# x by whole token tiles, per-tile opening groups, and another order of the modulation pieces

### What does this kernel compute?

```python
mod = jax.nn.silu(c) @ w_ada[l] + b_ada[l]              # (B, 6D)
sh1, sc1, g1, sh2, sc2, g2 = [m[:, None, :] for m in jnp.split(mod, N_MOD, axis=-1)]
h = rmsnorm(x, norm_mix[l]) * (1 + sc1) + sh1
if l % 2 == 0:
    proj = h @ w_in0[e]                                   # (B, L, D_PROJ0)
    a, xin, bg, cg = jnp.split(proj, [D_POOL, D_POOL + D_SCONV, D_POOL + 2 * D_SCONV], axis=-1)
    ya, npool = pool_mixer(a, pool_prev[e], start_pos, w_pool[e], s_pool[e])
    yc, nconv = causal_dwconv(cg * xin, sconv_prev[e], sconv_w[e], sconv_b[e])
    mix = jnp.concatenate([ya, bg * yc], axis=-1) @ w_out0[e]
else:
    ...
x = x + g1 * mix
h = rmsnorm(x, norm_ffn[l]) * (1 + sc2) + sh2
up, nffn = causal_dwconv(h @ ffn_up[l], ffn_prev[l], ffn_conv_w[l], ffn_conv_b[l])
ga, va = jnp.split(up, 2, axis=-1)
x = x + g2 * ((jax.nn.gelu(ga) * va) @ ffn_down[l])
```

### What was edited?

The input x is laid out by token tiles in DRAM and in SBUF, so that a tile of 512 tokens is one load with 16 KB in a row for each partition, and the sample tokens get a tensor of their own. The squares of all three tiles of stream A come first, then two modulation portions, the sums and the reciprocal roots of all tiles, the other two portions, and the scaling tile by tile. The first two pooling groups run their first token tile, then their second, then the sample tile. In the first stage the background is six empty steps, the norm of B and four modulation pieces in place of twelve; the other eight pieces go to the early list of the second stage. In the norm of stream A inside a stage, the sample tile is scaled first. The limit of nine pieces in flight at the start is gone. `pump` is also called between the two token tiles of a projection, and once more for each head in the second layer's mixer.

```diff
@@ -159,7 +159,7 @@
 
-    xp_d = din("xp", [128, 8, SEQ])
+    xp_d = din("xp", [4, 128, 8, 512])
     xs_d = din("xs", [128, 8, 128])
...
@@ -194,8 +194,9 @@
 
-    xa_t = sb("xa", [128, 8, 1152])
-    xb_t = sb("xb", [128, 8, 1024])
+    xa_t = sb("xa", [128, 2, 8, 512])
+    xs_t = sb("xs_t", [128, 8, 128])
+    xb_t = sb("xb", [128, 2, 8, 512])
     ha_t = sb("ha", [128, 8, 1152], BF16)
...
@@ -293,6 +294,9 @@
 
+    def xseg(st, k, c0, n):
+        return st.x[:, c0 // 512, k, c0 % 512:c0 % 512 + n]
+
     def xK(st, k, *tis):
...
@@ -378,8 +382,10 @@
 
-    def h_main(st, slot, mm, pr, tis=(0, 1)):
+    def h_main(st, slot, mm, pr, tis=(0, 1), mid=None):
         for ti in tis:
+            if ti == 1 and mid is not None:
+                mid()
             gemm(PP[pr][:, ti * 512:(ti + 1) * 512], PK(pr, ti), hterms(st, slot, mm, ti * 512, 512),
...
@@ -505,7 +511,7 @@
                     for k in (k0, k0 + 1):
-                        stt(bg_t[:, k % 4, :], st.x[:, k, off:off + 512], modp(sc + k), rst(ti), ALU.mult, ALU.mult,
+                        stt(bg_t[:, k % 4, :], xseg(st, k, off, 512), modp(sc + k), rst(ti), ALU.mult, ALU.mult,
                             xK(st, k, ti) + [("rstd", ti), ("mod", sc + k)], [("bg", k % 4)])
...
@@ -551,26 +557,16 @@
         yield from g_stats(st)
-        for ti in range(3 if st.samp else 2):
+        for ti in ((2, 0, 1) if st.samp else (0, 1)):
             yield from g_apply(st, ti, which)
...
 
-    def g_mix(*gens):
-        gens = list(gens)
-        while gens:
-            for g in list(gens):
-                try:
-                    next(g)
-                    yield
-                except StopIteration:
-                    gens.remove(g)
-
-    def g_seq(gens):
-        for g in gens:
-            yield from g
+    def g_idle(n):
+        for _ in range(n):
+            yield
 
...
@@ -633,7 +629,8 @@
     def residual(st, m, pr, gate):
-        stt(st.x[:, m, 0:1024], PP[pr][:, :], modp(gate + m), st.x[:, m, 0:1024], ALU.mult, ALU.add,
+        stt(st.x[:, :, m, :], PP[pr][:, :].rearrange("p (t n) -> p t n", n=512), modp(gate + m), st.x[:, :, m, :],
+            ALU.mult, ALU.add,
             PK(pr) + xK(st, m, 0, 1) + [("mod", gate + m)], xK(st, m, 0, 1))
...
@@ -730,17 +727,27 @@
                 pcopy(E[ei][:, 0:15], cpool_t[:, g, :], [("cpool", g)], EK(ei, 0, 1))
 
+        pre_pr = {}
+
         def P_S1(g):
             ei = g % 3
...
                 slots["a"] = W.get(("in0", g // 2))
             sl = slots["a"]
-            pr = newpair()
+            opening = st.i == 0 and g < 2
+            if opening and g == 0:
+                for g_ in range(2):
+                    pre_pr[g_] = newpair()
+                    h_main(st, sl, g_, pre_pr[g_], (0,))
+            pr = pre_pr[g] if opening else newpair()
+            if opening:
+                h_main(st, sl, g % 2, pr, (1,))
             if st.samp:
                 h_samp(st, sl, g % 2)
                 a, k = exts[g % 2]
                 act(ap3(a, 23)[:, :, 15:23], v3(pS[:, 0:128]), AF.Copy, [SK], k)
-            h_main(st, sl, g % 2, pr)
+            if not opening:
+                h_main(st, sl, g % 2, pr, mid=pump)
             if g % 2 == 1:
                 W.free(sl)
...
@@ -820,21 +827,21 @@
                 act(E[2][:, 1024:1152], pS[:, 0:128], AF.Copy, [SK], EK(2, 2))
-            h_main(st, slots["x"], mm, prx)
+            h_main(st, slots["x"], mm, prx, mid=pump)
             act(E[2][:, 0:1024], PP[prx][:, :], AF.Copy, PK(prx), EK(2, 0, 1))
...
                 tt(esamp(ei)[:, :, 2:10], v3(pS[:, 0:128]), v3(E[2][:, 1024:1152]), ALU.mult, [SK] + EK(2, 2), EK(ei, 2))
-            h_main(st, slots["c"], mm, prc)
+            h_main(st, slots["c"], mm, prc, mid=pump)
             tt(E[ei][:, 2:1026], PP[prc][:, :], E[2][:, 0:1024], ALU.mult, PK(prc) + EK(2, 0, 1), EK(ei, 1))
...
                 act(bgt[:, 1024:1152], pS[:, 0:128], AF.Copy, [SK], bgk)
-            h_main(st, slots["b"], mm, prb)
+            h_main(st, slots["b"], mm, prb, mid=pump)
             act(bgt[:, 0:1024], PP[prb][:, :], AF.Copy, PK(prb), bgk)
...
@@ -1009,6 +1016,7 @@
                 V_S3(nblk - 1)
+            pump()
             if hd > 0 and st.samp:
...
@@ -1215,20 +1223,21 @@
 
+    def load_x(st, ti, reads=()):
+        load(st.x[:, ti, :, :], xp_d[2 * st.i + ti], [("x", st.i, k, ti) for k in range(8)], reads)
+
     def setup():
...
         load(par_t[:, :], par_d[:, :], ["par"])
-        for k in range(8):
-            load(xa_t[:, k, 0:512], xp_d[:, k, 0:512], xK(A_, k, 0))
-        load(xa_t[:, :, 1024:1152], xs_d[:, :, :], [("x", 0, k, 2) for k in range(8)])
+        load_x(A_, 0)
+        load(xs_t[:, :, :], xs_d[:, :, :], [("x", 0, k, 2) for k in range(8)])
+        load_x(A_, 1)
         for g in range(2):
...
             pset(E[g][:, 0:15], 0.0, EK(g, 0, 1))
-        for k in range(8):
-            load(xa_t[:, k, 512:1024], xp_d[:, k, 512:1024], xK(A_, k, 1))
         pset(ones_bf[:, :], 1.0, ["ones"])
...
@@ -1243,41 +1252,33 @@
         fst.clear()
         fst["n"] = 0
-        W.limit = 9
         W.tick()
         setup()
         sq_main(A_, 0, range(8))
+        sq_samp(A_)
+        sq_main(A_, 1, range(8))
         ada = ada_gens(0, 0, 8)
-        for g in ada[:3]:
+        for g in ada[:2]:
             run(g)
             W.tick()
-        sums(A_, 0)
-        rstd_pow(0, 4)
-        run(ada[3])
-        bcast(0)
-        rcopy(0)
+        for ti in range(3):
+            sums(A_, ti)
+        rstd_pow(0, 9)
+        for ti in range(3):
+            bcast(ti)
+            rcopy(ti)
+        for g in ada[2:]:
+            run(g)
+            W.tick()
         run(g_apply(A_, 0, 0))
-        sq_main(A_, 1, range(8))
-        sq_samp(A_)
-        sums(A_, 1)
-        sums(A_, 2)
-        rstd_pow(4, 5)
-        W.limit = 10 ** 6
-        W.tick()
-        bcast(1)
-        rcopy(1)
-        bcast(2)
-        rcopy(2)
         run(g_apply(A_, 1, 0))
         run(g_apply(A_, 2, 0))
-        for k in range(8):
-            load(xb_t[:, k, 0:512], xp_d[:, k, 1024:1536], xK(B_, k, 0), reads=[("mod", 15)])
-        for k in range(8):
-            load(xb_t[:, k, 512:1024], xp_d[:, k, 1536:2048], xK(B_, k, 1), reads=[("mod", 15)])
-        bg_stage("m0A", [], ada_gens(0, 8, 14) + [g_mix(g_norm(B_, 0))] + ada_gens(0, 14, 20), True)
+        for ti in range(2):
+            load_x(B_, ti, [("mod", 15)])
+        bg_stage("m0A", [], [g_idle(6)] + norm_gens(B_, 0) + ada_gens(0, 8, 12), True)
         mixer0(A_)
         bg_end()
-        bg_stage("m0B", [], norm_gens(A_, 1), False)
+        bg_stage("m0B", ada_gens(0, 12, 20), norm_gens(A_, 1), False)
         mixer0(B_)
         bg_end()
...
@@ -1373,7 +1374,7 @@
         sl = slice(16 * i, 16 * i + 16)
-        xp = x_prompt[i].T.reshape(8, 128, SEQ).transpose(1, 0, 2)
+        xp = x_prompt[i].T.reshape(8, 128, 4, 512).transpose(2, 1, 0, 3)
         xs = x_sample[sl].reshape(128, D).T.reshape(8, 128, 128).transpose(1, 0, 2)
```

More of the change, by code:

```diff
@@ L312, in reset @@
             self.later = []
-            self.limit = 10 ** 6
         def get(self, spec):
@@ L339, in tick @@
             self.later = []
-            while self.issued < min(len(self.specs), self.limit) and None in self.busy:
+            while self.issued < len(self.specs) and None in self.busy:
                 s = self.busy.index(None)
@@ L467, in sq_main @@
         for k in ks:
-            act(st.h[:, k, off:off + 512], st.x[:, k, off:off + 512], AF.Square, xK(st, k, ti), hK(st, k, ti),
+            act(st.h[:, k, off:off + 512], xseg(st, k, off, 512), AF.Square, xK(st, k, ti), hK(st, k, ti),
                 scale=1.0 / 32)
     def sq_samp(st):
-        act(st.h[:, :, 1024:1152], st.x[:, :, 1024:1152], AF.Square, [("x", 0, k, 2) for k in range(8)],
+        act(st.h[:, :, 1024:1152], xs_t[:, :, :], AF.Square, [("x", 0, k, 2) for k in range(8)],
             [("h", 0, k, 2) for k in range(8)], scale=1.0 / 32)
@@ L516, in g_apply @@
         else:
-            tt(bgs_v, st.x[:, :, 1024:1152], rst(2).unsqueeze(1).to_broadcast([128, 8, 128]), ALU.mult,
+            tt(bgs_v, xs_t[:, :, :], rst(2).unsqueeze(1).to_broadcast([128, 8, 128]), ALU.mult,
                [("x", 0, k, 2) for k in range(8)] + [("rstd", 2)], bgk01)
@@ L590, in fin_one @@
         o, ks = stage_slot()
-        stt(o[:, 0:n], st.x[:, k, c0:c0 + n], par(P_NFIN + k), rs_ap, ALU.mult, ALU.mult,
+        stt(o[:, 0:n], xseg(st, k, c0, n), par(P_NFIN + k), rs_ap, ALU.mult, ALU.mult,
             xK(st, k, c0 // 512) + rkeys + ["par"], ks)
@@ L643, in residual_samp @@
            [SK, ("mod", gate + m), ("mod", gate + m + 1)], ["tms"])
-        xv = st.x[:, m:m + 2, 1024:1152].rearrange("p m (b s) -> p m b s", s=8)
+        xv = xs_t[:, m:m + 2, :].rearrange("p m (b s) -> p m b s", s=8)
         ks = xK(st, m, 2) + xK(st, m + 1, 2)
@@ L1199, in ffn @@
                      [("w", slots[m // 2])], [slotK(s, c0, n) for s in js])
```

(2 more changed lines are left out.)

### Where does the old version spend its time?

The page is one execution under the profiler, slowest core; times in us unless marked ns, Lnnn a source line. Parts: engine busy times, 40 slices in busy tenths (PEclk is TensorE's granted clock), DMA queues, the critical chain, the costliest instruction groups (busy, mean ns, idle before and its releaser), DMA issues.

```text
span 1605.1 us, 26628 instructions; the slowest of 8 cores (1590.0 to 1605.1 us)
## 1 busy us (share of the span) xinstructions
PE 1447.7 (90%) x9294; PEld 759.8 (47%) x9294; DVE 1028.4 (64%) x1027; ACT 803.8 (50%) x986; POOL 291.0 (18%) x677
## 2 busy tenths in 40 slices
PE   1368899799999999999997998899999999999997
PEld 0234444354554545454354665544454544444445
DVE  0336464756759777857864533466866977676986
ACT  1445124545647563846553623454746664564462
POOL 1110111112111122222212110111111111221220
PEclk9979999999999999999998999999999999999998
DMA  9983643498645769444433453445554544444633
GB/s 174 238 151 61 115 75 58 79 158 148 111 91 98 125 110 148 80 73 68 77 63 64 87 91 52 79 86 91 99 86 90 90 88 76 69 77 94 158 51 106
DMA packets 74471, 157.97 MB, mean 98 GB/s; under 512 B 8674, under 2 KB 36834, under 8 KB 74340
## 3 DMA queue, kind: packets, MB, share of 16 engines
q0 software_dynamic: 33984, 120.34, 45.6%
q1 hardware_dynamic: 40356, 35.94, 8.0%
HBM read 258.71 MB, written 17.85 MB: 172 GB/s over the span
## 4 chain that ended last, share of the span: by engine, by line
PE 70%; DVE 9%; ACT 8%; issue 5%; DMA 4%; SPq 3%; POOL 1%; DVEq 0%; ACTq 0%; POOLq 0%
PE pp L375 63%; PE pS L375 4%; DVE Y L394 3%; SPq L407 3%; PE pN L375 2%; ACT Y L391 2%; ACT E L391 2%; DMA E<-stf 2%; ACT ha L391 2%; DMA o_pool_s<-R 2%; ACT hb L391 1%; DVE bg L394 1%; DVE R L398 1%; DVE bg L398 1%; DVE xb L394 1%
## 5 line engine op out<-in xcount | busy, mean ns | idle before, releaser
L394 DVE SCALAR_TENSOR_TENSOR Y<-E,par_t,Y 128x1184 f32<-128x1184 f32 (+1 forms) x368 | 502.0, 1366 | 273.2 <-ACT Y L391 246.4
L375 PE MATMUL pp<-ha,wsl 128*128 128x512 bf16 (+1 forms) x1840 | 428.2, 385 | 3.1 <-DVE xa L394 3.1
L375 PE MATMUL pp<-R,wsl 128*128 128x512 bf16 (+1 forms) x1928 | 423.1, 376 | 0.9 <-ACT E L391 0.5
L375 PE MATMUL pp<-hb,wsl 128*128 128x512 bf16 x1792 | 402.2, 384 | 7.4 <-DVE xb L394 6.3
L391 ACT ACTIVATE E<-pp 128x1024 f32<-128x1024 f32 x192 | 196.4, 1023 | 333.3 <-PE pp L375 318.1
L375 PEld LDWEIGHTS pp<-R,wsl 128*128 128x128 bf16 x1928 | 187.1, 98 | 211.2 <-issue 3.7
L375 PEld LDWEIGHTS pp<-hb,wsl 128*128 128x128 bf16 x1792 | 176.6, 99 | 222.8 <-issue 20.2
L375 PEld LDWEIGHTS pp<-ha,wsl 128*128 128x128 bf16 x1840 | 178.2, 100 | 197.8 <-issue 18.6
L391 ACT ACTIVATE Y<-E,par_t 128x1184 f32<-128x1184 f32 (+1 forms) x184 | 240.8, 1310 | 35.2 <-DVE R L398 17.5
L398 DVE TENSOR_TENSOR R<-Y 128x1184 bf16<-128x1184 f32 (+1 forms) x86 | 112.1, 1304 | 5.3 <-ACT Y L391 4.9
L391 ACT ACTIVATE Y<-Y 128x1184 f32<-128x1184 f32 (+1 forms) x88 | 97.9, 1112 | 17.9 <-DVE Y L394 17.6
(11 more groups left out here) (106 smaller groups left out, 998.0 us busy)
## 6 DMA issues: line engine op xcount, KB each, us to landing
wsl<-ffn_up POOLq DMA_DIRECT2D x88, 512.0 KB, 5.8
wsl<-w_ada POOLq DMA_DIRECT2D x48, 512.0 KB, 7.3
wsl<-ffn_down POOLq DMA_DIRECT2D x32, 448.0 KB, 5.2
wsl<-w_in POOLq DMA_DIRECT2D x16, 512.0 KB, 8.1
wsl<-w_out POOLq DMA_DIRECT2D x16, 512.0 KB, 7.0
wsl<-ffn_down POOLq DMA_DIRECT2D x16, 512.0 KB, 5.6
wsl<-w_uv POOLq DMA_DIRECT2D x16, 512.0 KB, 6.2
E<-stf SPq DMA_DIRECT2D x88, 80.0 KB, 3.8
```

Of the source, the lines that this page charges most:

```text
L375: add("pe", lambda e, l=l, r=r, i=i: e.matmul(out_ap, lhsT=l, rhs=r, start=(start and i == 0), stop=(stop and i == n - 1)), reads=rk, writ ...
L394: add("dve", lambda e: e.scalar_tensor_tensor(out=out, in0=in0, scalar=scalar, in1=in1, op0=op0, op1=op1), reads=reads, writes=writes)
```

### How long did it take before?

| | before |
|---|---|
| time, median of 3 runs | 1602.04 us (1601.56 to 1606.31) |
| profiled execution, its own time | 1606.64 us |
| its span, slowest core (7) | 1605.1 us |
| spans of the 8 cores | 1590.0 to 1605.1 us |
| PE busy | 1447.7 us, 90% |
| DVE busy | 1028.4 us, 64% |
| ACT busy | 803.8 us, 50% |
| chain that ended last | PE 70%, DVE 9%, ACT 8%, issue 5%, DMA 4%, SPq 3% |

### What did the forecast say?

The prediction took the kernel's opening to be bound by loading: 1602 us, less 21 for the earlier carried state, plus 1 for the eight moved pieces, gave 1582 us, 8 times in 10 between 1570 and 1594 us.

### Faster or slower?

Run time went down by 0.96%.

| | before | after |
|---|---|---|
| time, median | 1602.82 us (4 runs) | 1587.61 us (4 runs) |
| ratio, 95% interval | | 0.9904 [0.9881, 0.9926] |
| profiled execution, its own time | 1606.64 us | 1590.76 us |
| its span, slowest core | 1605.1 us (core 7) | 1589.2 us (core 4) |
| spans of the 8 cores | 1590.0 to 1605.1 us | 1572.6 to 1589.2 us |

A forecast was written before the change was run, and what follows sets the result against it.

The forecast's parts named there:

- The opening is bound by loading, and matmuls start near 55 us: First 100 us: DMA engines full; first matmul needs 13.5 MB, about 53 us, so matmuls start near 55 us, 20 us sooner.
- The carried state lands near 90 us, 21 us sooner: Group 3 in the opening: its carried state, still behind 4 MB of stream B, lands near 90 us instead of 111.6 us.
- The lead stays: From 160 to 240 us TensorE is busy 72 of 80 us, so the lead stays, less 1 us for eight moved pieces.
- The pumps count as zero: The middle pumps, between the token tiles of a projection, were counted as zero gain.
- The new layout of the residual as zero: The new layout of the residual was counted as zero gain.
- The way to a slower kernel: Stream B's 2 MB loads stall ScalarE, state loads queue, moved pieces delay next stage's norm: 1609 us; slower 0.06.

### Why the time is near the forecast, and which terms were wrong

**The main cause.** The kernel went from 1602.8 to 1587.6 us (ratio 0.9904) for two reasons. One is a single added `pump()` for each head of the second layer's mixer: alone in the kernel before it made a ratio of 0.9936 [0.9910, 0.9962], about 10 us, and taken out of the changed kernel it raised the ratio to 0.9965. The other is the opening together with the place of the modulation pieces. By large loads of x and the new order, the first pooling group is evicted at 66.5 us in place of 81.4 us, and of these 15.0 us the median core still has 7.6 us ahead of the second layer. With the old order put back the ratio was 0.9954 [0.9933, 0.9975], with x in loads of 256 KB 0.9982 [0.9945, 1.0019]. This lead needs the eight modulation pieces out of the first stage: with them behind the norm of stream B the ratio was 1.0007 [0.9983, 1.0031], and with the background of both stages exactly as before the median core lost about 10 us again, so that no more stayed than the pump brings alone.

**The opening is bound by loading, and matmuls start near 55 us: right.** The forecast read this from a DMA share of 0.99 in the first 100 us and from the bytes that the first matmul needs. They start at 52.4 us. What makes it possible is not the order alone: with small loads of x in the new order, the last squares ran at 51.56 us and the first eviction came at 85.6 us. In the changed kernel the two tiles are squared from 17.00 and 31.40 us on. The first, a load of 2 MB, landed 14.9 us after its issue; in loads of 256 KB, its last part had come at 42.66 us. The modulation pieces pay with 31.0 us in place of 24.0 us. That delays little: the last modulation matmuls, at 47.53 us, had waited for ScalarE and not for a load. From the second tile's arrival on, the rows show a chain of work (squares, sums, roots and their broadcast, the last modulation) up to the scaling at 50.64 us. The Trainium skill's page "DMA: Bandwidth & Descriptors" says in its section "Queues, rings and completion order" that a DMA engine takes turns between its queues packet by packet. No trace here shows the turns; what they show is that the hardware queue moved its 35.9 MB in 35428 packets in place of 40356, and that x came ahead of the other queue's pieces.

**The carried state lands near 90 us, 21 us sooner: right, but its worth was mis-sized.** The state of group 3 landed at 87.05 us in place of 111.6 us, each on the slowest core (86.3 and 104.6 us in the median core). But group 3 was evicted only 10.9 us sooner in the median core. Group 2 did find its weights, and then waited for its own state until 83.89 us, behind a store of 12.47 us and a load of 4.87 us, so TensorE reached group 3 only after its state was there. And the row of the forecast came from one late core: it was read on a core that evicted group 3 at 112.1 us, where the median core did at 106.6 us.

**The lead stays: this step failed.** It went from 10.9 us at group 3 to 23.3 us at the end of the first stage, and to 13.0 us behind the residuals of the second. The forecast charged the eight moved pieces 1 us, by the free DMA share of the second stage. They cost 10.3 us there, and the waits are not for bandwidth alone. The waits of the changed kernel in that stretch, and the issue of the output weights that the second one is for:

```profile
PE pN L379 <- DVE mod L404: 4.1, 1, 4.1
PE pS L379 <- DMA wsl<-w_out: 2.6, 1, 2.6
```

```profile
183.59 1.09 POOL L367 DMA_DIRECT2D wsl<-w_out  x2 [2.03 <-PE pN L379]
```

TensorE holds for a modulation sum that DVE has queued behind a convolution. It then holds for output weights whose loads could be issued only when the matmuls of a modulation piece were done. After these gaps the first residual's matmuls ran at 8.45 us in place of 7.07 us: from the first eviction of the second stage to the end of the residuals the granted clock was 0.93 (176.5 to 225.2 us), where it had been 1.00 (200.7 to 238.2 us), an estimated 3 us of the 10.3 us. With the pieces put back into the first stage this loss was zero. But the first stage needs them out: with them behind the norm it ended 8.5 us behind the kernel before, and with the background of both stages exactly as before the lead was 5 to 7 us at its end, on the two cores whose granted clock was that of the other runs. So the move trades about 17 us won in the first stage for 10 lost in the second. The forecast had neither.

A further 5.4 us of lead goes between the residuals and the end of the first layer. The kernels with the old order and with the pieces behind the norm lose 4.8 and 7.5 us there as well, while the kernel before with the pump alone loses nothing. Followed eviction by eviction, most of it goes at one place, the start of the ConvFFN of stream A: from eviction 12 to 18 each of the five kernels with the other new parts takes 4.1 to 5.1 us longer than the kernel before, and the one with the pump alone does not (0.1 us less). TensorE's waits there, of the kernel before and of the changed one:

```profile
PE pS L375 <- DVE ha L398: 7.2, 1, 7.2
PE pS L375 <- ACT E L391: 2.7, 1, 2.7
```

```profile
PE pS L379 <- ACT E L397: 9.4, 1, 9.4
PE pp L379 <- ACT E L397: 3.1, 1, 3.1
```

Before, TensorE waited for the sample tile, which was scaled last. Now that tile is scaled first, and TensorE waits longer, for ScalarE to evict; the granted clock is lower as well (0.67 and 0.78 in the two stretches of 10 us behind 285 us, where 0.83 and 0.83 had been granted behind 288 us). That points to the changed order of the norm's tiles. It was not tried alone, so the middle pumps, which share out the same norm, are not excluded.

**The pumps count as zero: this failed, to the good.** The forecast set the middle pumps at zero and did not name the one for each head, which is worth 10 us. The waits for the norm's sums, 21.0 us in the two mixer stages of the second layer, stood in the trace before; the forecast never looked past 240 us. **The new layout of the residual as zero: right.** A residual on xa takes 1278 ns before and after.

**The way to a slower kernel** that the forecast named came in part. ScalarE did not stall on the squares of stream B: its two loads had landed by 75.6 us, and the squares start at 84.97 us without a wait. The moved pieces did cost, as said.

The forecast of 1582 us was thus close by luck, by errors that cancel: it expected 20 us from the opening and the moved pieces, of which the median core had 7.6 us left ahead of the second layer, and nothing from the pump, which gave 10.7 us behind it.

### What carries over to other kernels?

A lead won in the opening has to be followed through every later stage, by the same event in both traces and over all cores; here a 15 us lead became 23, 13 and 8 us. Background work cost here by where it made TensorE meet an unfinished result and by the weight slots that it held, at a DMA share that looked free: look for the waits on its sums in every stage, also in those that a change seems to touch only in passing. Order of work and size of loads go together: either alone brought none of the lead at the first group.

### What did the runs show of the hardware?

Eight loads of 256 KB, issued behind eleven others, held SyncE's queue for 32.71 us, while a load of 2 MB with 16 KB in a row per partition was issued in 0.44 us. The first such load landed in 14.9 us, with a second DMA queue busy beside it, and the second was there 28.5 us after its issue; a load an eighth as large had taken 13.0 us in the median. That was not expected. What is shown is these landing times and the slower landing of the other queue's pieces (31.0 in place of 24.0 us), not how the engines share their time.
